# Latent attention with late softmax factors, and fourteen expert weight units loaded ahead

## The diff under test

In latent attention the exponentials are transposed as they are, without the division. The reciprocal sums are kept for every step, spread over the output's rows by products with the identity once for each group of four heads, and multiplied into the summed values. TensorE alternates single transposes with the scores, ScalarE alternates copies with exponentials.

For the experts, gathered rows and one-hot marks are kept for two groups of four experts instead of all four; marks of groups 2 and 3 are written inside the expert loop, and the gathers of group 1 move from the loop's experts 0 to 2 to experts 1 and 2. The room goes to weight slots: 14 units are loaded in the router's stage: eight as before, five once the output matrix is multiplied, and one once the router's logits and the sum of squares are done. Eleven of the slots turn in the ring afterwards; three are used once. The late six slots go. In the router a zero tile and a copy of the probabilities are dropped and some tiles overlaid.

```diff
@@ latent_attention, tensor
-            def transposes(n):
-                for i in range(4):
-                    pe.wait_ge(normed, at + 1)
...
+            def transpose(n, i):
+                pe.wait_ge(exped, 4 * n + i + 1)
+                bank_free(i, n)
...
+            def spread_factors(g, pair):
...
+                for b in range(NB):
+                    for h in range(2):
+                        i = 2 * pair + h
+                        last = pe.matmul(banks[pair][64 * h:64 * h + 64, b * BLOCK:(b + 1) * BLOCK],
+                                         factor[:, NB * g + b, i:i + 1].to_broadcast([P, 64]), prog.IDENT[:], start=True, stop=True)
+                last.then_inc(spread, 1)
...
             for n in range(STEPS):
-                transposes(n)
+                transpose(n, 0)
+                transpose(n, 1)
                 if n + 2 < STEPS:
-                    scores(n + 2)
+                    nope_scores(n + 2, 0)
+                transpose(n, 2)
+                if n + 2 < STEPS:
+                    nope_scores(n + 2, 1)
+                transpose(n, 3)
+                if n + 2 < STEPS:
+                    rope_scores(n + 2)
+                if n % NB == NB - 1:
+                    for pair in range(2):
+                        spread_factors(n // NB, pair)
                 values(n)
@@ latent_attention, vector
-            def normalise(n):
-                for i in range(4):
...
-                    dve.tensor_scalar(T[n % 2][:, i, :], T[n % 2][:, i, :], stats[:, n % 2, i, 2:3], None,
-                                      ALU.mult).then_inc(normed, 1)
+            def invert(n):
+                dve.wait_ge(exped, 4 * n + 4)
+                dve.reciprocal(factor[:, n, :], total[:, n % 2, :]).then_inc(inverted, 1)
+
+            def scale_outs(g):
...
+                    dve.tensor_tensor(SCALED[:, pair, :], outs[pair], WIDE[:, pair, :], ALU.mult).then_inc(out_scaled, 1)
@@ latent_attention, scalar
             for n in range(STEPS):
-                copies(n)
-                if n + 2 < STEPS:
-                    exponentials(n + 2)
+                for i in range(4):
+                    copy(n, i)
+                    if n + 1 < STEPS:
+                        exponential(n + 1, i)
                 if n % NB == NB - 1:
...
+                    keep_factors(n // NB)
@@ slots of the weights
-EARLY, LATE = 8, 6
-LATE_FROM = 138
+EARLY, N_SLOTS = 8, 14
+STRIPS, SPARE, MARKS_END, ROWS_A, ROWS_B, OUTPUTS, NEXT_ROWS = range(EARLY - 1, N_SLOTS)
+ONE_USE = (STRIPS, OUTPUTS, NEXT_ROWS)
+FIRST_UNITS = list(range(EARLY - 1)) + [SPARE, MARKS_END, ROWS_A, ROWS_B, OUTPUTS, NEXT_ROWS, STRIPS]
+KEPT_ROWS = 2 * GROUP
...
-    return {(GROUP * (grp - 1) + 3 * k // KD, 3 * k % KD): (grp, k) for grp in range(1, GROUPS) for k in range(KD)}
+    spots = {(GROUP * (grp - 1) + 3 * k // KD, 3 * k % KD): (grp, k) for grp in range(2, GROUPS) for k in range(KD)}
+    spots.update({(1 + k // 4, 2 * (k % 4)): (1, k) for k in range(KD)})
+    return spots
...
-            slot = min((s for s in last if s != NARROW_SLOT), key=last.get)
+            slot = min((s for s in last if s not in ONE_USE), key=last.get)
@@ memory_output, sync
-            for u in range(EARLY):
-                load_unit(prog, sp, u)
+            for u, slot in enumerate(FIRST_UNITS):
+                if slot < EARLY:
+                    load_unit(prog, sp, u)
+            sp.wait_ge(prog.unit_done, g.base + g.n)
+            for u, slot in enumerate(FIRST_UNITS):
+                if slot >= EARLY and slot != OUTPUTS:
+                    load_unit(prog, sp, u)
+            sp.wait_ge(logitsT, 1)
+            sp.wait_ge(summed, KD - 1)
+            load_unit(prog, sp, FIRST_UNITS.index(OUTPUTS))
@@ experts
-            for g in range(EARLY, UNITS):
-                if moe.before[g] is not None:
-
-                    sp.wait_ge(done, moe.before[g] + 1)
-                elif g == LATE_FROM:
-
-                    sp.wait_ge(gathered, GROUPS * KD)
+            for g in range(N_SLOTS, UNITS):
+                sp.wait_ge(done, moe.before[g] + 1)
                 load_unit(prog, sp, g)
...
-            for grp in range(1, GROUPS):
-                mark(grp)
+            mark(1)
             for e in range(EXPERTS):
...
+                if e % GROUP == GROUP - 1 and e // GROUP + 2 < GROUPS:
+                    mark(e // GROUP + 2)
```

More of the change, by code:

```diff
@@ L111, in __init__ @@
         self.ada_landed = [nc_sem(f"ada_landed_late{s}") for s in range(3)]
-        self.expert_landed = [nc_sem(f"expert_landed{i}") for i in range(EARLY + LATE + 1)]
+        self.expert_landed = [nc_sem(f"expert_landed{i}") for i in range(N_SLOTS)]
         first = self.expert_landed[-1].num + 1
@@ L2020, in latent_attention @@
         NB, PAIRS = LAT // BLOCK, MLA_HEADS // 2
-        STEPS = MLA_HEADS // 4 * NB
+        GROUPS_OF = MLA_HEADS // 4
+        STEPS = GROUPS_OF * NB
         T1, PT1 = reg.take("T1", [P, 4, LAT]), reg.take("PT1", [P, 4, LAT])
@@ L2025, in latent_attention @@
         zeros = reg.take("ZEROS", [P, LAT])
-        stats = reg.take("STATS", [P, 2, 4, 4])
+        least_of, total = reg.take("LEAST", [P, 2, 4]), reg.take("TOTAL", [P, 2, 4])
+        factor = reg.take("FACTOR", [P, STEPS, 4])
+        WIDE, SCALED = reg.take("WIDE", [P, 2, LAT]), reg.take("OUTS", [P, 2, LAT])
         PS, Y = prog.PS, prog.Y
@@ L2030, in latent_attention @@
         zeroed, scored, least, exped = prog.sem("zeroed"), prog.sem("scored"), prog.sem("least"), prog.sem("exped")
-        inverted, normed = prog.sem("inverted"), prog.sem("normed")
+        inverted, spread = prog.sem("inverted"), prog.sem("spread")
         turned, copied, attended = prog.sem("turned"), prog.sem("copied"), prog.sem("attended")
-        out_hi, out_free = prog.sem("out_hi"), prog.sem("out_free")
+        out_scaled, out_hi, out_lo = prog.sem("out_scaled"), prog.sem("out_hi"), prog.sem("out_lo")
+        wide_kept = prog.sem("wide_kept")
         transformed, z_hi, z_lo = prog.sem("transformed"), prog.sem("z_hi"), prog.sem("z_lo")
@@ L2044, in _, with nope_scores, rope_scores @@
         def _(pe):
-            def scores(n):
-                g, b = n // NB, n % NB
-                q = slice(b * BLOCK, (b + 1) * BLOCK)
+            def nope_scores(n, pair):
+                g, q = n // NB, slice(n % NB * BLOCK, (n % NB + 1) * BLOCK)
                 if n >= 1:
-                    pe.wait_ge(least, 4 * n)
-                for i in range(4):
+                    pe.wait_ge(least, 4 * (n - 1) + 2 * pair + 2)
+                for i in (2 * pair, 2 * pair + 1):
                     pe.matmul(strip(i), prog.QN[rows(i), 2 * g + i // 2, q], prog.KN[rows(i), 2 * g + i // 2, :],
                               start=True, stop=False)
+            def rope_scores(n):
+                g, q = n // NB, slice(n % NB * BLOCK, (n % NB + 1) * BLOCK)
                 for i in range(4):
@@ L2055, in scores @@
                               start=False, stop=True).then_inc(scored, 1)
+            def scores(n):
+                nope_scores(n, 0)
+                nope_scores(n, 1)
+                rope_scores(n)
             def fourier(c):
@@ L2063, in fourier, with bank_free @@
                 last.then_inc(transformed, 1)
-            def transposes(n):
-                for i in range(4):
-                    at = 4 * n + i
-                    pe.wait_ge(normed, at + 1)
[L2069 to L2075, removed]
+            def bank_free(i, n):
+                if n == 0 and i < 2:
+                    pe.wait_ge(z_lo, i + 1)
+                elif n % NB == 0 and i < 2:
+                    pe.wait_ge(wide_kept, 2 * (n // NB - 1) + i + 1)
+                else:
+                    pe.wait_ge(copied, 4 * n + i - 1)
+            def transpose(n, i):
+                pe.wait_ge(exped, 4 * n + i + 1)
+                bank_free(i, n)
+                for c in range(LAT // P):
+                    last = pe.transpose(banks[i % 2][:, c * P:(c + 1) * P], T[n % 2][:, i, c * P:(c + 1) * P], prog.IDENT[:])
+                last.then_inc(turned, 1)
+            def spread_factors(g, pair):
+                if pair == 0:
+                    pe.wait_ge(inverted, NB * (g + 1))
+                pe.wait_ge(copied, 4 * NB * (g + 1) - 1 + pair)
+                for b in range(NB):
[4 more added lines that the diff above has]
+                last.then_inc(spread, 1)
             def values(n):
@@ L2082, in values @@
                     if b == 0 and g >= 1:
-                        pe.wait_ge(out_free, 2 * (g - 1) + pair + 1)
+                        pe.wait_ge(out_scaled, 2 * (g - 1) + pair + 1)
                     pe.wait_ge(copied, 4 * n + 2 * pair + 2)
@@ L2109, in minima @@
             def minima(n):
+                if n >= 2:
+                    dve.wait_ge(turned, 4 * (n - 2) + 4)
                 for i in range(4):
@@ L2112, in minima @@
```

(129 more changed lines are left out.)

## The computation

```python
def mla_attention(u_q, u_kv, u_kr, cos, sin, g_q_lat, w_q_up, g_kv_lat, w_kv_up):   # 8 heads
    ...
    def block(args):                       # 128 queries
        qn_b, qr_b = args
        s = (jnp.einsum("bqhd,bkhd->bhqk", qn_b, k_nope)
             + jnp.einsum("bqhd,bkd->bhqk", qr_b, k_rope))
        p = jax.nn.softmax(s.astype(jnp.float32) * scale, axis=-1).astype(v.dtype)
        return jnp.einsum("bhqk,bkhd->bqhd", p, v)
    ...

def expert_choice_moe(h, w_router, w_gate, w_up, w_down):
    cap = CAPACITY_FACTOR * S // N_EXPERTS                 # 64 rows for each of 16 experts
    aff = jax.nn.softmax((h @ w_router).astype(jnp.float32), axis=-1)
    gates, idx = lax.top_k(aff.swapaxes(1, 2), cap)
    xin = jax.vmap(lambda hb, ib: hb[ib])(h, idx)
    a = jnp.einsum("becd,edf->becf", xin, w_gate)
    b = jnp.einsum("becd,edf->becf", xin, w_up)
    y = jnp.einsum("becf,efd->becd", jax.nn.silu(a) * b, w_down)
    y = y * gates.astype(y.dtype)[..., None]
    ...                                                    # added back at the rows' places
```

## The kernel as it stood

| what | before |
|---|---|
| median time | 2555.9 us |
| the profiled execution's own time | 2557.19 us |
| its span | 2555.3 us |
| mean granted clock of TensorE | 0.968 |
| TensorE busy | 2375.0 us, 93% |
| VectorE busy | 1225.4 us, 48% |
| ScalarE busy | 860.2 us, 34% |
| transfers | 387.51 MB, mean 152 GB/s |
| expert weight units | 1024.0 KB each, median 17.0 us from issue to landing |

### Profiler output for the unedited kernel

The page is one execution under the profiler, slowest core; times in us unless marked ns, Lnnn a source line. Parts: engine busy times, 40 slices in busy tenths (PEclk is TensorE's granted clock), DMA queues, the critical chain, the costliest instruction groups (busy, mean ns, idle before and its releaser), DMA issues. The chain is left out here.

```text
span 2555.3 us, 33774 instructions
## 1 busy us (share of the span) xinstructions
PE 2375.0 (93%) x13722; PEld 1815.8 (71%) x13722; DVE 1225.4 (48%) x1918; ACT 860.2 (34%) x1318; POOL 33.5 (1%) x57
## 2 busy tenths in 40 slices
PE   6998979999999979799899999997998989999997
PEld 4983779999999976577688888874797743333322
DVE  3698546542555241475564465655553332222224
ACT  5133553321333241385443244355454311100101
POOL 0000000000000001100000000000000000000000
PEclk8999989999999989899899999999999989999999
DMA  5256302121112136001223223210241469999996
GB/s 240 74 156 252 132 33 75 58 79 53 59 65 85 48 116 244 31 2 42 89 93 108 90 95 102 87 59 1 83 150 34 172 268 422 421 421 421 421 421 264
DMA packets 74242, 387.51 MB, mean 152 GB/s; under 512 B 8576, under 2 KB 12928, under 8 KB 43264
## 3 DMA queue, kind: packets, MB, share of 16 engines
q1 hardware_dynamic: 74112, 385.66, 39.8%
HBM read 380.22 MB, written 2.10 MB: 150 GB/s over the span
## 5 line engine op out<-in xcount | busy, mean ns | idle before, releaser
L264 DVE TENSOR_TENSOR WLO<-RAW,WHI 128x1024 fp32r<-128x1024 f32 (+3 forms) x226 | 279.1, 1236 | 705.4 <-ACT WHI L253 704.8
L309 PE MATMUL PS<-XNH,WHI 128*128 128x384 f32 (+2 forms) x1888 | 593.7, 358 | 15.5 <-DVE WLO L264 4.7
L309 PE MATMUL PS<-XNH,WLO 128*128 128x384 f32 (+2 forms) x1888 | 585.7, 354 | 0.0
L309 PE MATMUL PS<-XNL,WHI 128*128 128x384 f32 (+2 forms) x1888 | 585.4, 354 | 0.0
L253 ACT ACTIVATE WHI<-RAW 128x1024 fp32r<-128x1024 f32 (+3 forms) x226 | 241.4, 1068 | 805.0 <-PE PS L309 786.0
L309 PEld LDWEIGHTS PS<-XNH,WHI 128*128 128x128 f32 x1888 | 349.1, 189 | 53.9 <-issue 14.7
L309 PEld LDWEIGHTS PS<-XNL,WHI 128*128 128x128 f32 x1888 | 349.5, 189 | 31.0 <-issue 2.4
L309 PEld LDWEIGHTS PS<-XNH,WLO 128*128 128x128 f32 x1888 | 349.0, 189 | 29.9
L2787 PE MATMUL PS<-RAWM,XS 128*64 128x512 f32 x1016 | 238.3, 601 | 17.2 <-DMA RAWM<-experts 16.4
L2787 PEld LDWEIGHTS PS<-RAWM,XS 128*64 128x64 f32 x1016 | 66.3, 136 | 153.4 <-issue 93.6
L309 PE MATMUL PS<-HH,WHI 128*128 128x384 f32 (+1 forms) x528 | 158.1, 353 | 0.0
(11 more groups left out here) (357 smaller groups left out, 2585.1 us busy)
## 6 DMA issues: line engine op xcount, KB each, us to landing
RAWM<-experts SPq DMA_DIRECT2D x191, 1024.0 KB, 17.0
RAW<-up SPq DMA_DIRECT2D x88, 512.0 KB, 3.2
ADAW<-ada SPq DMA_DIRECT2D x40, 1024.0 KB, 8.6
RAW<-down SPq DMA_DIRECT2D x32, 704.0 KB, 4.1
RAW<-pw SPq DMA_DIRECT2D x24, 512.0 KB, 3.4
ADAL<-ada SPq DMA_DIRECT2D x8, 1024.0 KB, 7.0
RAW<-qkv SPq DMA_DIRECT2D x12, 512.0 KB, 3.3
RAW<-w_in SPq DMA_DIRECT2D x10, 512.0 KB, 3.4
```

The lines of the kernel that those rows point to most:

```text
L264: dve.tensor_tensor(prog.WLO[:, at % SPLITS, 0:to.length], prog.RAW[:, at % RAWS, 0:to.length], f32(prog.WHI[:, at % SPLITS, 0:to.length]) ...
L309: last = pe.matmul(prog.PS[:, to, at:at + b - a], w, x[:, k, a:b], start=(k == 0 and n == 0), stop=(k == g.k - 1 and n == 2))
```

## Timing with the edit

New time over old: 0.989, so faster.

The changed kernel took 2528.55 us (median) against 2555.18 us of the kernel before measured with it: 26.6 us less, a ratio of 0.989 with a 95% interval of 0.9873 to 0.9908. The forecast was 2538.5 us with a range down to 2531: the direction was right, the gain half as large again as forecast. One of the changed kernel's four executions ran in a slow state, 4006.97 us at a mean granted clock of 0.553 against 0.973 to 0.974 in the others; the ratio leaves it out.

What follows compares the result with a forecast made beforehand. The prediction took TensorE's steps with waits for ScalarE's copies to bound latent attention, weight transfers, closely followed by TensorE, the experts. 6 + 2.5 - 3 plus about 12 gave 17.5 us off 2555.9: 2538.5 us, range 2531 to 2547.

Steps and rivals of the forecast that it cites:

- The experts: Experts stage: five units fewer to load behind its opening, 5 x 2.49 = 12.4 us on transfers, counted as 11 to 12.
- TensorE could not give back much more: Experts stage: TensorE idles only 16.4 us for weights in the whole stage, so both limits lie close together.
- The attention: Latent attention: alternation and no division before transposes cut steps from 8.40 to about 7.4 us; 6 + 2.5 - 3 us.
- one quiet step: Latent attention: an 8.40 us step with 1.39 us of waiting for copies; some 6 us over steps with scores.
- the start: Start of latent attention, where the division stands ahead of the first transposes: 2 or 3 us more gained.
- The cost of the late factors: Latent attention: small spreading products and one more multiplication behind the last values give back about 3 us.
- the attention's term: Latent attention's whole gain in the sum: 6 + 2.5 - 3, that is 5.5 us.
- The other side: TensorE paces the experts, later gathers and marks stall it, added products eat attention's gain: 2559 us; chance of slower 0.02.

Runs made afterwards that it cites:

- the experts' part alone: The changed kernel with the whole latent attention of before: 2545.86 us against 2557.12 us of the kernel before, ratio 0.9957.

## Afterwards

### Why the prediction was wrong in size, and right in kind

The main cause of the 26.6 us: five weight units moved into a gap in which next to nothing was transferred, and the order of the queues in latent attention. The first is worth 11.3 us: with the attention of before in the changed kernel, the time was 2545.9 us against 2557.1. The second is worth the 11 us inside the attention (74.5 instead of 85.6 us): with the late factors kept but transposes, copies and exponentials back in their old order, the attention took 85.3 us. The late factors that name the change are worth nothing net: with the division put back, the alternation kept and the splitting of the outputs moved ahead in VectorE's queue, the kernel took 2529.4 us at a ratio of 0.9898, against 0.989 for the change. By the traces they cost 2.3 us inside the attention (74.5 against 72.2 us), and the stretch behind it, up to the first expert weight product, is 2.2 us shorter after them (264.8 against 267.0 us).

**The experts: right.** The prediction counted five units at 2.49 us less on transfers that run at about 421 GB/s, and took 11 to 12 us. Measured: 11.3 us in time with the experts' part alone (7.4 to 14.6 by the interval), and 11.0 us between the first and the last weight product of the changed kernel (466.9 to 455.9 us). With the eleven turning slots kept and the head start undone, the products take 465.4 us, so 9.5 us come from the earlier transfers and 1.5 us, hardly more than the scatter of 1.1, from the deeper ring. The Trainium skill, HBM Reference, Specifications (TRN2), gives about 425 GB/s for a core that streams alone; the trace agrees, with 421. That TensorE could not give back much more also held: its idle time for weights fell from 16.4 to 8.9 us, and for the first 348 us of the stage it now has no pause for weights beyond the first product's 0.6 us. There it sets the pace: from 2134 to 2147 us the load queue waits 12.0 us for products to free slots, and the rate dips to 357 and 392 GB/s in single slices of the transfers.

**The attention: the mechanism was right, the sum failed.** The prediction took one quiet step, 8.40 us with 1.39 us of waiting for ScalarE's copies behind four exponentials, set 7.4 us against it and took the difference once for each step with scores: 6 us. The step became 7.28 us. But only the second to fourth of eight steps had been 8.4 us, and they gave 3 x 1.13 = 3.4 us. It allowed 2 to 3 us for the start and nothing for the fifth step, and these two steps gave 12.0 us, more than the 11.0 that remained net:

- The first step fell from 14.33 to 7.72 us. Before, ScalarE's first copies stood behind the second step's exponentials, these behind its minima, and these behind VectorE's first four divisions; TensorE idled 4.67 us and then ran at half its clock. The timeline of VectorE, ScalarE and TensorE there, and the window of 1732 to 1736 us with TensorE's granted clock as the third number from the end, both of the kernel before:

```profile
1728.48 0.48 DVE L2120 TENSOR_SCALAR T<-T,STATS 128x512 f32<-128x512 f32 x1
1728.88 0.68 DVE L2112 CUSTOM_DVE_ANT_0 T<-PS,ZEROS 128x512 f32<-128x512 f32 x1
...
1732.44 1.05 ACT L2158 ACTIVATE PT<-PS 128x512 f32<-128x512 f32 x2
...
1733.16 1.94 PE L2074 MATMUL PS<-IDENT,T 128*128 128x128 f32 x8 [4.67 <-ACT PT L2158]
...
1735.03 3.65 PE L2051 MATMUL PS<-KN,QN 64*128 64x512 f32 x8
```

```profile
1732.00:1736.00 4.00, 2.84 (x10) 2.07 (x12) 1.67 (x6) 2.69 (x6) 0.00 (x0) 0.50 0.03 6
```

  The granted clock is 0.50, which is 1.2 of 2.4 GHz. The 1.94 us and the 3.65 us of scores behind it stand against 1.11 and 1.99 us at full clock: 2.5 us of the 6.6. The alternation alone, with the division, brings this step to 9.25 us where the clock holds (10.79 in a profile where it fell); dropping the division takes the last 1.5, and 0.8 us more ahead of the step. These 2.3 us are what the prediction allowed for the division at the start; the rest of the first step's gain belongs to the alternation, which it had counted at 1 us a step.
- The fifth step fell from 12.64 to 7.28 us. Its values wait for the PSUM banks of the first four heads' outputs, and before, VectorE read these only behind the divisions and minima for the next steps. The timeline of before, with ScalarE's high halves, VectorE's low halves and the values:

```profile
1768.55 1.05 ACT L2176 ACTIVATE XNH<-PS 128x512 fp32r<-128x512 f32 x2
1776.79 1.28 DVE L2128 TENSOR_TENSOR XNL<-PS,XNH 128x512 fp32r<-128x512 f32 x2
1777.53 1.97 PE L2088 MATMUL PS<-PT,VT 128*64 128x128 f32 x32 [3.21 <-DVE XNL L2128]
```

  The changed code reads the outputs ahead of the minima. That this is a matter of place alone is shown by the two kernels with the division kept: 13.05 us with the splitting behind, 7.29 us with it ahead, and 6.0 us between their times (4.6 us when each is set against the kernel before measured with it). Of the 5.8 us in the step 4.1 are the wait and 1.6 a clock of 0.50 behind it. The wait stands in the timeline of before some 17 us behind the last line that the prediction read, and it was left out of the sum.

**The cost of the late factors: sized too small.** The prediction had 3 us. Measured: 1.8 us for the spreading products in the fourth step and 2.9 us more from the last step to the next stage, together 4.7 us. Of what they save inside the attention, 1.5 us in the first step and 0.8 us ahead of it are left once the alternation is there, so the attention with the division and the alternation was the shorter one, 72.2 against 74.5 us.

So the step that failed is the attention's term: 5.5 us, half of the 11.0 measured in it. The quiet middle of a pipeline was taken for the whole; its first step was sized by the division alone, and the handover between two groups of heads was put at nothing. A second gain was not in the sum at all, the 2.5 us in the stretch behind the attention (267.3 to 264.8 us), where the granted clock over the first 20 us was 0.91 before and 1.00 after. The trace's rows by engine put the cause in the queues: the Trainium skill, PSUM — Partial Sum Buffer, Engine vs sequencer instructions, says that the queues of ScalarE and VectorE are strictly first in, first out. The trace agrees: the low halves, whose data were ready at 1757.4 us in the kernel with the division, started at 1765.45, when VectorE had done what stood ahead of them.

**The other side.** The prediction's way to a slower kernel, that later gathers and marks stall the experts, did not come: inside the expert loop TensorE's gathers show no idle time ahead of them, and with the head start undone but the later marks and gathers kept, the stage was no longer than before (465.4 against 466.9 us).

What stays open: some 2 us between the timed difference, 26.6 us, and what the changed stages account for (11.3 + 11.0 + 2.5), which lies within the interval, what keeps the granted clock up behind the attention, and the 3.2 us by which the profiled executions differ ahead of any changed code.

### What to carry to other kernels

Read the first step and every handover of a pipeline by themselves before multiplying the gain of its middle step: here those two places held 12 us and three middle steps 3.4. Where a wait names a copy or a read-out, ask first what stands ahead of it in that engine's queue; moving one call brought the kernel with the division from 2535.4 to 2529.4 us, as far as the late factors brought it (2528.6). A stage that ends waiting for transfers gains most of its head start: five units of 2.49 us each, 12.4 us, loaded in an earlier gap gave 9.5 us here.

### What the runs showed of the hardware

TensorE's clock fell behind the attention in the kernels that keep the division and not in those with late factors. The window of the first 20 us of the next stage, before and after (the granted clock is the third number from the end):

```profile
1798.65:1818.65 20.00, 20.00 (x87) 16.06 (x88) 7.89 (x14) 8.24 (x16) 0.00 (x0) 0.91 0.32 106
```

```profile
1784.46:1804.46 20.00, 20.00 (x94) 16.27 (x95) 9.46 (x15) 8.54 (x17) 0.00 (x0) 1.00 0.33 106
```

It was 0.91 in all four profiled kernels with the division and 1.00 in all three with late factors, and the stretch from there to the first expert product was 266.5 to 267.3 us in the four and 264.5 to 264.9 in the three. TensorE idles longer ahead of that stage in the kernels where the clock holds (2.7 to 2.8 against 2.0 us), so this one pause does not decide it; they also have 1.97 us more of products just ahead of the last values. No run tells what does. Inside the attention the granted clock fell to 0.50 behind pauses of TensorE of 4.67, 4.08 and 3.29 us, and behind one of 1.75 us in one of two kernels whose first steps are the same; behind one of 3.21 us, in the fifth step of the kernel before, it stayed at 1.00. The length of the last pause alone does not tell whether it falls.
